# Two buffers instead of four for the high parts of the attention layer's weights

## What was changed

The high buffers of the attention layer use slot 3 alone. Slot 4 receives expert unit (1, 1) of the last stage behind the last value unit. Expert unit (1, 0), which goes to slot 3, waits for `half_done` 12 instead of 10. Some splits stand later in ScalarE's and VectorE's order.

```diff
-        HIGHS = (2, 4)
+        HIGHS = (2, 2)
@@ SyncE, attention units
+                if name == "o0":
+                    sp.wait_ge(es.up_done, NE)
+                    expert_unit(1, 1, 1, 1)
                 sp.wait_ge(*last[name])
@@ SyncE, second expert layer
-            expert_layer(1, FIRST_UNITS[:2] + FIRST_UNITS[3:4] + FIRST_UNITS[2:3] + FIRST_UNITS[4:5] + FIRST_UNITS[6:9] + FIRST_UNITS[5:6] + FIRST_UNITS[9:],
-                         {(0, 0): [(half_done, 8)], (0, 1): [(half_done, 10)], (0, 2): [(half_done, 12)], (1, 0): [(half_done, 10)], (1, 1): [(half_done, 12)],
+            expert_layer(1, FIRST_UNITS[:4] + FIRST_UNITS[6:9] + FIRST_UNITS[5:6] + FIRST_UNITS[9:],
+                         {(0, 0): [(half_done, 8)], (0, 1): [(half_done, 10)], (0, 2): [(half_done, 12)], (1, 0): [(half_done, 12)],
@@ ScalarE, residual_norm
                 split_high(NA + 1)
+                stream_high(1, XQ, GA_B)
                 split_high(NA + 2)
-                stream_high(1, XQ, GA_B)
                 squares_of(1)
                 split_high(NA + 3)
@@ ScalarE, attention
-            for i in range(4):
-                if i >= 2:
-                    take_q(i)
-                split_high(NA + 4 + i)
+            split_high(NA + 4)
+            take_q(2)
+            split_high(NA + 5)
+            take_q(3)
+            split_high(NA + 6)
+            split_high(NA + 7)
             exps(0)
             exps(1)
             split_high(NA + 8)
@@
             split_high(NA + 9)
             exps(2)
             take_q(6)
+            turned_probs(1)
+            take_q(7)
+            exps(3)
             split_high(NA + 10)
-            turned_probs(1)
-            exps(3)
-            take_q(7)
+            turned_probs(2)
             split_high(NA + 11)
-            turned_probs(2)
             wo_split_high(0)
@@ VectorE, residual_norm
                 split_low(NA + 1)
+                stream_low(1, XQ, GA_B)
                 split_low(NA + 2)
-                stream_low(1, XQ, GA_B)
-                split_low(NA + 3)
                 dve.wait_ge(rstd_ready, 2 * TB)
                 for t in range(TB):
                     vs(diag_B[:, t, :], ...)
+                split_low(NA + 3)
@@ VectorE, attention
             split_low(NA + 10)
             mixed_probs(3)
+            masked(4)
             split_low(NA + 11)
-            masked(4)
             masked(5)
```

## What the kernel has to compute

```python
def diff_attention(h, k_sh, v_sh, w_q, lam, subln_g, w_out, lambda_init):
    q = (h @ w_q).reshape(Bsz, S, B_HEADS, 2, B_HEAD_DIM)
    ...
        s = jnp.einsum('mbhqd,mbhkd->mbhqk', qblk, k_sh) * scale
        p = jax.nn.softmax(jnp.where(mask, s, -jnp.inf), axis=-1)
        p = p[0] - lam_full * p[1]
        return jnp.einsum('bhqk,bhkv->bhqv', p, v_sh)
    ...
    o = rmsnorm(o, subln_g, SUBLN_EPS) * (1.0 - lambda_init)
    return o @ w_out

def reference(...):              # 256 rows of 1024, float32
    h = h + hgrn2_mixer(...)     # layer 0
    h = h + hier_moe(...)        # 32 experts, 6 MB of weights each
    k_sh, v_sh = shared_kv(h, kv_norm_g, w_kv)
    h = h + diff_attention(...)  # layer 1: the change acts here
    h = h + hier_moe(...)        # 32 experts
    return rmsnorm(h)
```

## Where the time went without the edit

| | before |
|---|---|
| median of 3 runs | 1148.25 us |
| profiled execution, its own time | 1145.78 us |
| its span | 1144.0 us |
| TensorE busy | 882.4 us (77%) |
| VectorE busy | 286.6 us (25%) |
| ScalarE busy | 241.8 us (21%) |
| chain that ended last | DMA 60%, PE 35% |
| granted TensorE clock, 590 to 720 us | 1.00 |
| DMA GB/s in 600:610, 610:620, 620:630, 630:640 | 384, 269, 100, 115 |
| DMA GB/s in 640:650, 650:660, 660:670, 670:680 | 211, 163, 259, 339 |
| DMA GB/s in 680:690, 690:700, 700:710, 710:720 | 344, 433, 369, 415 |

### Its profile

The page is one execution under the profiler, slowest core; times in us unless marked ns, Lnnn a source line. Parts: engine busy times, 40 slices in busy tenths (PEclk is TensorE's granted clock), DMA queues, the critical chain, the costliest instruction groups (busy, mean ns, idle before and its releaser), DMA issues.

```text
span 1144.0 us, 23535 instructions
## 1 busy us (share of the span) xinstructions
PE 882.4 (77%) x10284; PEld 547.3 (48%) x10284; DVE 286.6 (25%) x625; ACT 241.8 (21%) x469; POOL 76.1 (7%) x143
## 2 busy tenths in 40 slices
PE   7999999866676576667689999996666666766665
PEld 6988865433333243333369887553333333333332
DVE  4664541111001011111158854211111110101011
ACT  5765331100000000000056653110000000000001
POOL 1112000000000000000001020000000000000000
PEclk9999999989889898998999999998998988989888
DMA  9864989999999999999996489999999999999997
GB/s 355 276 238 169 368 356 429 426 429 429 429 428 429 427 424 430 429 427 428 428 382 245 149 325 393 421 426 429 429 428 429 429 430 427 429 429 429 427 429 297
DMA packets 52546, 444.22 MB, mean 388 GB/s; under 512 B 8922, under 2 KB 11156, under 8 KB 27668
## 3 DMA queue, kind: packets, MB, share of 16 engines
q1 hardware_dynamic: 52384, 443.51, 93.7%
q10 hardware_dynamic: 116, 0.03, 0.0%
HBM read 442.48 MB, written 1.05 MB: 388 GB/s over the span
## 4 chain that ended last, share of the span: by engine, by line
DMA 60%; PE 35%; DVE 2%; issue 1%; ACT 1%; SPq 0%; POOL 0%; POOLq 0%; DVEq 0%
DMA ring<-in_expert_w_gu_dram 52%; PE PS L683 17%; PE PS L882 8%; DMA ring<-in_expert_w_down_dram 7%; PE PS L906 2%; PE PS L918 2%; PE PS L860 2%; PE PS L662 1%; PE PS L867 1%; PE PS L731 0%; PE PS L894 0%; PE PS L733 0%; DMA H<-in_x_dram 0%; PE PS L629 0%; PE PS L1076 0%
## 5 line engine op out<-in xcount | busy, mean ns | idle before, releaser
L882 PE MATMUL PS<-ring,WK 128*32 128x256 f32 x4000 | 288.1, 439 | 222.3 <-DMA ring<-in_expert_w_gu_dram 222.0
L882 PEld LDWEIGHTS PS<-ring,WK 128*32 128x32 f32 x4000 | 142.2, 123 | 354.1 <-DMA ring<-in_expert_w_gu_dram 177.7
L1827 DVE TENSOR_TENSOR WK<-WK,PS 128x128 f32<-128x128 f32 x64 | 18.4, 287 | 673.9 <-ACT WK L1419 673.9
L906 PE MATMUL PS<-ring,HG 128*32 128x256 f32 x1984 | 120.1, 380 | 2.9 <-DVE HG L1829 1.8
L1419 ACT ACTIVATE WK<-PS 128x128 f32<-128x128 f32 x64 | 17.8, 278 | 486.1 <-PE PS L882 485.9
L918 PE MATMUL PS<-WK 32*128 32x256 f32 x1024 | 96.6, 448 | 6.7 <-ACT WK L1423 1.0
L543 POOL TENSOR_TENSOR WK<-WK,rw 128x256 f32<-128x256 f32 x64 | 39.5, 617 | 792.8 <-PE PS L894 774.6
L906 PEld LDWEIGHTS PS<-ring,HG 128*32 128x32 f32 x1984 | 63.2, 110 | 48.7 <-DMA ring<-in_expert_w_down_dram 8.6
L683 PE MATMUL PS<-WK_rounded,ring_rounded 128*128 128x256 f32 x304 | 73.0, 284 | 0.0
L860 PE MATMUL PS<-XN,WK 128*32 128x256 f32 x1024 | 70.2, 392 | 0.9 <-DVE WK L1838 0.8
L1623 DVE TENSOR_TENSOR ring_rounded<-ring,ring_rounded 128x2048 fp32r<-128x2048 f32 x26 | 59.5, 2290 | 35.9 <-ACT ring_rounded L1285 35.8
(11 more groups left out here) (262 smaller groups left out, 806.1 us busy)
## 6 DMA issues: line engine op xcount, KB each, us to landing
ring<-in_expert_w_gu_dram SPq DMA_DIRECT2D x124, 2048.0 KB, 40.7
ring<-in_expert_w_down_dram SPq DMA_DIRECT2D x60, 2048.0 KB, 40.3
ring<-in_a_w_in_dram SPq DMA_DIRECT2D x7, 2048.0 KB, 18.7
ring<-in_w_kv_dram SPq DMA_DIRECT2D x3, 2048.0 KB, 20.1
ring<-in_a_w_out_dram SPq DMA_DIRECT2D x2, 2048.0 KB, 13.6
spare<-in_expert_w_gu_dram SPq DMA_DIRECT2D x2, 2048.0 KB, 12.8
spare<-in_expert_w_down_dram SPq DMA_DIRECT2D x2, 2048.0 KB, 11.4
ring<-in_b_w_q_dram SPq DMA_DIRECT2D x2, 2048.0 KB, 17.1
```

The lines of the kernel that those rows point to most:

```text
L882: last = mm(PS[CAP * q:CAP * (q + 1), B_GU, 0:2 * FL].rearrange("p (a f) -> p a f", a=2), xe[:, k % 2, k // 2, :], cw[:, :, q, :], start=( ...
L906: last = mm(PS[CAP * q:CAP * (q + 1), B_Y, 0:YL], HG[:, c * CAP:(c + 1) * CAP], w[:, c, q * YL:(q + 1) * YL], start=(c == 0), stop=(c == L ...
L1827: vt(HH, HS, PS[:, B_GU, FL:2 * FL], ALU.mult).then_inc(ss.multiplied, 1)
```

## Measured

Run time went up by 4.2%.

The kernel became slower. The changed kernel took 1196.52 us, median of 4 runs (1195.04 to 1197.90), beside 1148.62 us, median of 4 runs of the kernel before (1147.86 to 1149.87): the ratio is 1.0422, 95% interval 1.0409 to 1.0435. The loss is 47.9 us. The profiled execution before took 1145.78 us, 2.8 less than the median, and the one after 1197.9 us, the highest of its four (spans 1144.0 and 1196.1). So differences between the two traces come out up to 4.2 us larger than those between medians.

A forecast was written before the change was run, and what follows sets the result against it. From 749.75 us on, arriving expert weights at 429 GB/s bound the kernel, so the end moves with the last attention value parts; 37.7 us of waits plus perhaps 2 us of clock led to 1188 us, range 1178 to 1197.

The forecast's parts named there:

- The path of the loss: Attention layer: TensorE's turns wait for mixes on VectorE that stand behind splits waiting for the half just ended; 37.7 us.
- No gain from the transfer: Expert loads into slots 3 and 4: same bytes in by half_done 12, nothing won; opposite case 4.9 us, 1143.4 us, faster 0.03.
- The waits: TensorE before five turns of probabilities in the attention layer: 9.4, 7.5, 7.7, 5.4 and 7.7 us, sum 37.7 us.
- The clock: TensorE in the new gaps of the attention layer: a granted clock below full may add 2 us.
- Before half 5 and behind the values: Attention layer's start and end: the part before half 5 just fits, the tail after the values keeps its length.
- The order of the splits: ScalarE's and VectorE's programs in the attention layer: the later places of splits got no term of their own in the sum.

## Review

### Why the prediction missed its size

The prediction named 1188 us, 40 more than before, with a range from 1178 to 1197. The measured 1196.5 is 47.9 more and lies at the upper edge of that range. The path of the loss was forecast as it came; one term of the sum was far too small.

**Main cause.** With two buffers a split waits for the half two earlier, that is for the half that TensorE has just ended, and both programs have such a split ahead of masks, exponentials and mixes that TensorE's next turn needs. TensorE, ScalarE and VectorE, which worked side by side before, then work one after the other. TensorE waited 37.3 us for it in five turns and one set of scores, and the lower clock behind each gap cost about 10 us more; together that is nearly all of the 47.9. With the waits and the order alone, buffers and loads as before, the kernel took 1195.3 us against 1148.1; with two buffers, the changed loads, and the masks placed ahead of the waiting splits it took 1151.9.

**No gain from the transfer: right.** The prediction held that the earlier unit in the freed slot is paid back by the unit of the other slot, which waits from `half_done` 10 to 12, so that the same bytes are in by `half_done` 12. Without the early load, and with the waits and the order of the change, the time was 1195.3 us; with it 1196.5. The queue was busy earlier, 414 GB/s in 610:620 against 269, and then carried nothing from 640 to 660. Up to `half_done` 12 three expert units are issued either way: at 600.78 and two from 662.37 with the early load, three from 661.08 without it.

**The waits: right.** Forecast were 9.4 us at the first turn and 7.5, 7.7, 5.4 and 7.7 at the others, 37.7 in all. The trace has 8.5, 7.6, 7.8, 5.6 and 7.8, 37.3 in all. The first was put 0.9 too high; the durations named for it (1.9 + 2.3 + 5.9 less 0.9) give 9.2. The scores of head 2, forecast to run at once, were themselves held 6.7 us by VectorE's mask, but still ran before the probabilities were ready. Each wait was read off the two programs: find the split, the half it waits for, and what stands behind it on both engines until the turn can start.

**The clock: mis-sized, and this put the prediction off.** The step that failed is the term for the clock: "A granted clock below full in the new gaps may add 2 us", a size taken from no row. About 10 us were measured. In the changed kernel the gap itself, in 635:636, had a granted clock of 0.50, and the half behind it began at that level:

```profile
635.00:636.00 1.00, 0.00 (x0) 0.00 (x0) 0.88 (x5) 0.98 (x4) 0.00 (x0) 0.50 0.00 0
637.40:641.60 4.20, 4.20 (x21) 4.20 (x21) 0.00 (x0) 0.00 (x0) 0.00 (x0) 0.50 0.02 4
642.00:645.00 3.00, 3.00 (x27) 3.00 (x25) 0.00 (x0) 0.00 (x0) 0.00 (x0) 0.99 0.00 0
```

In 4.2 us at half the 2.4 GHz clock 21 matmuls ran, and then 27 in 3.0 us. The chain of the kernel before has the same work at full clock (halves 6 and 7, first part of half 8):

```profile
627.10 5.75 PE PS L683 x48
...
634.19 5.75 PE PS L683 x48
...
640.27 2.75 PE PS L683 x12
```

Half 6 took 7.86 us instead of 5.75, half 7 7.84 instead of 5.75, and the first parts of halves 8, 9 and 10 took 5.12, 4.06 and 4.30 instead of 2.75 each. These five differences sum to 9.4 us; the five turns themselves took 4.4 us instead of 1.9, 2.4 more (0.7 of that isn't the clock, as the turns took 2.6 at full clock behind filled gaps). That is 11.9 us in this trace; the same sum is 9.6 in the trace of the kernel with the waits and the order alone. With extra matmuls in the gaps the clock stayed up in all but one place and the kernel took 1188.3 us, 8.3 less; with the 1.6 us still lost there the price in medians is about 10, five times the 2 us forecast. The granted clock was 0.50 behind every one of the five gaps: in 637.40:641.60, 654.60:658.70, 671.00:675.50, 687.20:689.50 and 703.70:706.50. The Trainium skill, page "TensorE: Matmul & The Clock Gate", section "What's actually happening", names two states, idle or cold at 1.2 GHz and busy at 2.4 GHz; the trace agrees, with 0.50 in 637.40:641.60 and 0.99 in 642.00:645.00.

The total for the trace then closes to within 0.6 us: 37.3 of waits and 11.9 behind the gaps make 49.2, and the second expert stage starts 50.4 us later (760.58 against 710.14), 0.6 of which the trace had already lost before the first half began. From there to the end both kernels need the same within 2 us, 435.5 and 433.9, as the queue sets the pace at 429 GB/s in both.

**Before half 5 and behind the values: right.** The prediction said that the first part just fits and that the tail keeps its length. From 590 us on to the end of half 5 both traces take 35.6 us. From the first part of half 10 to the second expert stage they take 55.3 and 56.9 us, and 1.6 of the difference is that part at the lower clock.

**The order of the splits: put at nothing.** The changed order with four buffers and the old waits and loads cost 2.8 us over the whole layer. Its trace has three waits of 1.9 us in all before turns of probabilities, and one of 1.5 us instead of 0.4 before a turn of the products with the values. The trace of the changed kernel doesn't show this apart, since the large waits cover it. Which of the moved splits does it stays open; no run took the moves apart.

### What to carry to other kernels

When buffers are taken away, write down for each engine which finished work its next write now waits for, and look at what stands behind that write in its program: an engine works in order, so everything behind inherits the wait. Place the work that the waiting engine needs next (here mask, exponentials, mix) ahead of the instruction that waits for that engine; the same two buffers cost 3.8 us in one order and 47.9 in another. Count a gap on TensorE twice, once for its length and once for the slow matmuls after it, here about 2 us for each gap of 5.6 to 8.5 us.

### What was not expected of the hardware

The slow stretch was long beside the work behind the gap: half 6, 5.75 us of work at 2.4 GHz, started at 637.36 and had a granted clock of 0.50 in 637.40:641.60. Filling the five gaps with 487 small bf16 matmuls, work that is thrown away, made the kernel 8.3 us faster. The penalty also differs between traces with the same waits: in the kernel with the waits and the order alone, and the loads as before, halves 6 and 7 took 6.79 and 7.21 us with the same 37.3 us of waits, instead of 7.86 and 7.84.
